# A weight stream's ring: slots taken by order of release, and four more slots in the memory values' place

**Trace summary.** How to read it: one execution, slowest core, us unless ns; L and a number is a source line. 1 busy time by engine, 2 the same in 40 slices (tenths; PEclk the granted TensorE clock), 3 DMA queues, 4 the chain that set the end, 5 groups by cost and what they waited for, 6 DMA issues and landing times.

```text
span 325.3 us, 5221 instructions; the slowest of 8 cores (319.3 to 325.5 us)
## 1 busy us (share of the span) xinstructions
PE 307.4 (94%) x1931; PEld 233.4 (72%) x1931; DVE 204.7 (63%) x416; ACT 177.9 (55%) x338; POOL 32.6 (10%) x69
## 2 busy tenths in 40 slices
PE   8799899999999999999999999999899999999871
PEld 5476388898888689999996685996455666566530
DVE  2534877864688746567669978876748676831025
ACT  3567347746663444545558773677559966631012
POOL 3002960011010200502000000000000000000000
PEclk9799999999999999999999999999999999999978
DMA  6999882330634281229486999979999999999931
GB/s 131 291 289 312 302 264 86 136 126 29 229 131 129 87 299 25 112 75 346 163 249 245 307 311 349 331 250 289 313 355 339 345 304 315 340 352 328 343 126 32
DMA packets 21574, 76.32 MB, mean 235 GB/s; under 512 B 2411, under 2 KB 2539, under 8 KB 21549
## 3 DMA queue, kind: packets, MB, share of 16 engines
q1 hardware_dynamic: 21469, 75.73, 70.6%
q0 software_dynamic: 80, 0.26, 0.3%
HBM read 75.72 MB, written 0.26 MB: 234 GB/s over the span
## 4 chain that ended last, share of the span: by engine, by line
PE 77%; DMA 12%; DVE 5%; ACT 2%; SPq 1%; issue 1%; ACTq 0%
PE bank L1546 19%; PE bank L1548 19%; PE bank L1547 19%; PE bank L1847 7%; DMA more_m<-stream 6%; PE bank L1579 5%; DMA h<-own 4%; PE bank L1590 3%; DMA raw<-stream 3%; DVE w_l L549 2%; PE bank L1916 1%; PE bank L1653 1%; PE bank L1654 1%; SPq L632 1%; PE bank L1620 1%
## 5 line engine op out<-in xcount | busy, mean ns | idle before, releaser
L549 DVE TENSOR_TENSOR w_l<-raw,w_h 128x1024 fp32r<-128x1024 f32 x42 | 51.0, 1231 | 13.2 <-ACT w_h L543 13.0
L543 ACT ACTIVATE w_h<-raw 128x1024 fp32r<-128x1024 f32 x42 | 42.9, 1049 | 4.8 <-PE bank L1548 2.7
L1546 PE MATMUL bank<-w_h,a_l 128*66 128x512 f32 x94 | 38.6, 411 | 1.4 <-DVE a_l L1338 1.2
L1547 PE MATMUL bank<-w_l,a_h 128*66 128x512 f32 x94 | 37.0, 393 | 0.0
L1548 PE MATMUL bank<-w_h,a_h 128*66 128x512 f32 x94 | 36.9, 393 | 0.0
L1546 PE MATMUL bank<-w_h,x_l 128*128 128x256 f32 x128 | 36.8, 287 | 0.0
L1548 PE MATMUL bank<-w_h,x_h 128*128 128x256 f32 x128 | 35.9, 281 | 0.0
L1547 PE MATMUL bank<-w_l,x_h 128*128 128x256 f32 x128 | 35.9, 281 | 0.0
L549 DVE TENSOR_TENSOR w_l<-more,w_h 128x1024 fp32r<-128x1024 f32 x23 | 27.7, 1220 | 8.4 <-ACT w_h L543 8.4
L1546 PE MATMUL bank<-x_h,w_l 128*128 128x512 f32 x64 | 26.6, 415 | 0.0
L1548 PE MATMUL bank<-x_h,w_h 128*128 128x512 f32 x64 | 25.4, 397 | 0.0
(11 more groups left out here) (253 smaller groups left out, 675.1 us busy)
## 6 DMA issues: line engine op xcount, KB each, us to landing
raw<-stream SPq DMA_DIRECT2D x71, 512.0 KB, 9.0
more<-stream SPq DMA_DIRECT2D x36, 512.0 KB, 11.8
more_f<-stream SPq DMA_DIRECT2D x12, 512.0 KB, 16.0
more_m<-stream SPq DMA_DIRECT2D x12, 512.0 KB, 17.6
k_s<-stream SPq DMA_DIRECT2D x4, 512.0 KB, 13.2
raw<-stream SPq DMA_DIRECT2D x6, 256.0 KB, 7.1
lg<-stream SPq DMA_DIRECT2D x2, 512.0 KB, 16.0
pr<-stream SPq DMA_DIRECT2D x2, 512.0 KB, 16.9
```

Source lines behind the costliest of these rows:

```text
L543: nc.scalar.activation(cut_slot(c)[0], entry(r), ACT.Copy).then_inc(rounded, 1)
L549: nc.vector.tensor_tensor(o_l, entry(r), o_h.bitcast(F32), ALU.subtract).then_inc(split, 1)
L1546: nc.tensor.matmul(o, sl, mh, start=start, stop=False)
L1547: nc.tensor.matmul(o, sh, ml, start=False, stop=False)
```

**Timings so far.**

| what | value |
|---|---|
| time, median of 3 runs | 329.5 us (329.34 to 331.78) |
| the profiled execution's own time | 328.01 us |
| its span in the trace (slowest core, core 1) | 325.5 us |
| spans of the 8 cores | 319.3 to 325.5 us |
| TensorE (PE) busy, core 2's page | 307.4 us, 94% |
| VectorE / ScalarE busy, core 2's page | 63% / 55% |
| moved by DMA, core 2's page | 76.32 MB, mean 235 GB/s |
| granted TensorE clock, mean of the core | 0.985 to 0.994 |

**Task.**

```python
h += W_o [ rmsnorm_A(FoX(heads A)) ; rmsnorm_B(MoBA+ALiBi(heads B)) ]   # one input projection
h += cross-attention(rmsnorm(h), rmsnorm(mem))                          # 4 heads
h += W_down( silu(causal_dwconv3(x W_g)) * (x W_u) )                    # conv gated MLP
out = rmsnorm(h) * g_final
```

```python
def memory_cross_attention(a, mem_n, w_q, w_kv, w_o):
    q = (a @ w_q).reshape(B, S, N_CROSS_HEADS, CROSS_HEAD_DIM)
    k, v = jnp.split(mem_n @ w_kv, 2, axis=-1)
    s = jnp.einsum('bshd,bmhd->bhsm', q, k) * CROSS_HEAD_DIM ** -0.5
    p = jax.nn.softmax(s, axis=-1)
    o = jnp.einsum('bhsm,bmhd->bshd', p, v).reshape(B, S, D_MODEL)
    return o @ w_o
...
def conv_glu_ffn(a, w_up, conv_w, conv_b, w_down):
    g, u = jnp.split(a @ w_up, 2, axis=-1)
    gp = jnp.pad(g, ((0, 0), (CONV_WIDTH - 1, 0), (0, 0)))
    gc = conv_b + sum(conv_w[j] * gp[:, j:j + S] for j in range(CONV_WIDTH))
    return (jax.nn.silu(gc) * u) @ w_down
```

**Change tried.** The slots of the ring are assigned anew; what is computed stays the same. Slots are chosen by the estimated order in which they come free (`free_after`: half an entry after its index for a direct one, three entries earlier for one that is cut) from the entry of the first memory values on, instead of by the distance r - n. Four slots `more_t` are added in the place of the memory values (kind T): they are open once the last projection from `x` has been done, before the memory values are written there, and each is used once. The four slots over the memory keys open in two halves (kinds G and F), the first after the first half of the cross-attention's scores. The other openings move to other entries of the stream. Two cut entries of WO come ahead of the direct ones, one cut of WO is placed a memory-key unit earlier, and the last entries of the stream come in order of use (before, the third and second from last were swapped).

```diff
--- before.py
+++ after.py
@@ -97,7 +97,9 @@
     for c in [c for c in range(5, NW) if c != k3]:
         order += {W_IN + 2: [("ms", 0)], W_IN + 3: [("ms", 1)], W_IN + 4: [("mT", 0)], W_IN + 5: [("mT", 1)]}.get(c, [])
         order.append(("w", c))
-    order[-3:-1] = order[-2:-4:-1]
+    for c in (WO0 + 3, WO0 + 1):
+        order.remove(("w", c))
+        order.insert(order.index(("w", MEMV0 + 1)) + 1, ("w", c))
     return order
 
 
@@ -125,30 +127,36 @@
 HL_ALL = 8
 HL_MORE0 = WO0 + 1
 LEAD = 7
-MORE_K, MORE_V = 4, 4
-MORE = MORE_K + MORE_V
-MORE_K0 = RPOS[("w", MEMK0 + 8)]
-MORE_V0 = RPOS[("w", WO0 + 8)]
-MORE_M = 4
-MORE_S0 = RPOS[("w", WQ0 + 6)]
-MORE_F = 4
-MORE_F0 = RPOS[("w", UP0 + 6)]
-MORE_M0 = RPOS[("w", UP0 + 12)]
-MORE_L0, MORE_P0 = MORE_M0 + MORE_M, MORE_M0 + MORE_M + 1
-SLOTS = RAW + MORE + 1 + MORE_F + MORE_M + 2
+OPENING = {("w", MEMV0): ("T", 4), ("w", WO0): ("K", 4), ("w", WO0 + 10): ("V", 4), ("w", WO0 + 14): ("S", 1), ("w", UP0 + 4): ("G", 2),
+           ("w", UP0 + 8): ("F", 2), ("w", UP0 + 13): ("M", 4), ("w", UP0 + 17): ("L", 1), ("w", UP0 + 18): ("P", 1)}
+SLOT_KIND = ["R"] * RAW + [kind for kind, n in OPENING.values() for _ in range(n)]
+SLOTS = len(SLOT_KIND)
+FIRST_OF = {kind: e for e, (kind, _) in OPENING.items()}
+
+
+def free_after(e):
+
+    if e[0] != "w":
+        return -1
+    return e[1] + 0.5 if e[1] in DIRECT else e[1] - 3
 
 
 def ring_slots():
 
     slots, uses, before = [], [], []
+    free, last = {s: s - 2 * RAW for s in range(RAW)}, {}
     n = RAW
-    for r in range(NRING):
-        n += {MORE_K0: MORE_K, MORE_V0: MORE_V, MORE_S0: 1, MORE_M0: MORE_M, MORE_L0: 1, MORE_P0: 1, MORE_F0: MORE_F}.get(r, 0)
-        slots.append(next((s for s in range(n) if s not in slots), None))
-        if slots[r] is None:
-            slots[r] = slots[r - n]
-        uses.append(slots.count(slots[r]))
-        before.append(max((q for q in range(r) if slots[q] == slots[r]), default=None))
+    for r, e in enumerate(RING):
+        for s in range(n, n + OPENING.get(e, ("", 0))[1]):
+            free[s], n = -1, s + 1
+        s = min(free, key=lambda s: (free[s], s)) if r >= RPOS[("w", MEMV0)] else r % RAW
+        before.append(last.get(s))
+        last[s] = r
+        slots.append(s)
+        uses.append(slots.count(s))
+        free[s] = free_after(e)
+        if SLOT_KIND[s] == "T":
+            del free[s]
     return slots, uses, before
 
 
@@ -310,8 +318,8 @@
         if m == KT - 1:
             pe.append(("YN",))
             ew.append(("YN",))
-        if m >= KT - 2:
-            cut_chunk(WO0 + (1, 3)[m - (KT - 2)])
+        if m >= KT - 3:
+            cut_chunk(WO0 + (1, 3, 4)[m - (KT - 3)])
     for i in range(MT):
         unit(("MV", 0, i))
         cut_chunk(WO0 + (5, 6)[i])
@@ -414,9 +422,12 @@
         with in_turn() as sbt:
             x_h, x_l = sbt("x_h", [P, KT, SEQ], F32R), sbt("x_l", [P, KT, SEQ], F32R)
         with in_turn() as sbt:
+            sbt("below_more_t", [P, 4 * CH])
+            more_t = sbt("more_t", [P, 4, CH])
+        with in_turn() as sbt:
             km_h, km_l = sbt("km_h", [P, KT, MEM], F32R), sbt("km_l", [P, KT, MEM], F32R)
             vm_h, vm_l = sbt("vm_h", [P, MT, D], F32R), sbt("vm_l", [P, MT, D], F32R)
-        more_f = sb("more_f", [P, MORE_F, CH])
+        more_f = sb("more_f", [P, 4, CH])
         g_tok, u_tok = sb("g_tok", [P, 2, 512]), sb("u_tok", [P, 2, 256])
         g_t, g_c = sb("g_t", [P, 2, 4, TOK]), sb("g_c", [P, 2, 4, OWN])
         hid_f = sb("hid_f", [P, FT, OWN])
@@ -427,11 +438,11 @@
         with in_turn() as sbt:
             k_h, k_l = sbt("k_h", [P, NPAIR, SEQ], F32R), sbt("k_l", [P, NPAIR, SEQ], F32R)
             v_h, v_l = sbt("v_h", [P, NT, GW], F32R), sbt("v_l", [P, NT, GW], F32R)
-        more = sb("more", [P, MORE, CH])
+        more = sb("more", [P, 8, CH])
 
         with in_turn() as sbt:
             m_h, m_l = sbt("m_h", [P, KT, MEM], F32R), sbt("m_l", [P, KT, MEM], F32R)
-        more_m = sb("more_m", [P, MORE_M, CH])
+        more_m = sb("more_m", [P, 4, CH])
 
 
         qx = pr[:, :, :].rearrange("p a b -> p (a b)")
@@ -524,9 +535,10 @@
         def entry(r):
 
             s = SLOT[r]
-            views = [raw[:, n, :] for n in range(RAW)] + [more[:, n, :] for n in range(MORE)] + [flat(k_s)] + \
-                    [more_f[:, n, :] for n in range(MORE_F)] + [more_m[:, n, :] for n in range(MORE_M)] + \
-                    [flat(lg), flat(pr)]
+            views = [raw[:, n, :] for n in range(RAW)] + \
+                    [more_t[:, n, :] for n in range(4)] + \
+                    [more[:, n, :] for n in range(8)] + [flat(k_s)] + [more_f[:, n, :] for n in (0, 2, 1, 3)] + \
+                    [more_m[:, n, :] for n in range(4)] + [flat(lg), flat(pr)]
             return views[s]
 
         def entry_landed(eng, r):
@@ -612,19 +624,23 @@
                         sp.wait_ge(split, SPLITS[BEFORE[r]])
                     else:
                         sp.wait_ge(used, RING[BEFORE[r]][1] + 1)
-                if r == MORE_K0:
+                if RING[r] == FIRST_OF["T"]:
+                    sp.wait_ge(used, MEMK0)
+                if RING[r] == FIRST_OF["K"]:
                     sp.wait_ge(s_done, 10)
-                if r == MORE_V0:
+                if RING[r] == FIRST_OF["V"]:
                     sp.wait_ge(y_done, 2 * NPAIR)
-                if r == MORE_S0:
+                if RING[r] == FIRST_OF["S"]:
                     sp.wait_ge(pj_free, UPOS[("MK", KT - 1)] + 1)
-                if r == MORE_M0:
+                if RING[r] == FIRST_OF["G"]:
+                    sp.wait_ge(xs_done, 1)
+                if RING[r] == FIRST_OF["F"]:
+                    sp.wait_ge(xs_done, 2)
+                if RING[r] == FIRST_OF["M"]:
                     sp.wait_ge(used, MEMV2 + 4)
-                if r == MORE_L0:
+                if RING[r] == FIRST_OF["L"]:
                     sp.wait_ge(xp_turned, 2)
-                if r == MORE_F0:
-                    sp.wait_ge(xs_done, 2)
-                if r == MORE_P0:
+                if RING[r] == FIRST_OF["P"]:
                     sp.wait_ge(ox_turned, 2)
                 if RING[r] in HALVED:
                     for e, n in ((0, 0), (1, 0), (0, 1), (2, 0), (2, 1), (1, 1)) if r == 0 else ():
```

**Forecast.** TensorE was taken to bound the kernel nearly everywhere, the stream only at its end. With the stream 4 us ahead the last waits nearly vanish: 329.5 - 5 = 324.5 us, range 322.5 to 328.5 us.

**Effect.** The kernel now needs 1.2% less time.

The changed kernel takes 325.49 us (median of 4, 323.88 to 325.62) against 329.42 us for the kernel before in the same session: ratio 0.988, 95% interval 0.9839 to 0.9921, so 3.9 us or 1.2% faster. The profiled execution took 325.6 us; its core spans are 317.3 to 322.7 us (319.3 to 325.5 us before). In the first four runs under Experiments most cores ran at a granted clock near 0.95, which set the times of those runs (medians of 332.5 to 333.3 us, 332.25 us for the kernel before), so there only cores at 0.98 or more are compared, by their spans.

The account below looks back on a forecast made before the run.

Parts of the forecast that it names:

- Faster by over 1%: Whole kernel: the outcome given chance 0.72, against 0.20 for within 1% and 0.08 for slower by over 1%.
- The place: End of the down projection, from 304 us on: the one place where TensorE waits for the stream, 0.82 and 2.61 us.
- the ceiling: Last seven entries of the down projection: could end at 311.9 instead of 318.33 us, so at most 6.4 us won.
- The clock: Waits at the end of the down projection: clock fell to a mean of 0.87, part of the 6.4 us.
- The four new slots: Stretch from 125 to 150 us: 2 MB start before 140.38 us, about 6 us at the later rate.
- The lead: From the new slots to the kernel's end: slots lost after one use, so only 3 to 5 us reaches the end.
- waits that nearly vanish: Last waits of the down projection: with the stream 4 us ahead they nearly vanish, about 5 us off the end.
- Release order: Stretch with share 0.93: slots chosen by release and the keys' place opened in halves fill its small gaps; no separate size.
- The order of the last entries: End of the stream: restored order alone should spare about an entry's landing, 1.5 us.
- The way to the slower side: Middle of the kernel: a slot's release estimated too early holds back later entries, TensorE waits, near 333 us; slower chance 0.08.

Follow-up runs that it names:

- the first four runs under Experiments: Short last entries in the kernel before and the changed one; last entries' order alone; changed kernel without four new slots: mean core spans 318.0, 317.6, 320.6, 320.1 us.

**Why the prediction was right, and where its terms were off.**

**Main cause.** The change gains 3.9 us (329.4 to 325.5) because TensorE waits less for the weight stream in the down projection, the last TensorE stage, and no longer slows its clock there. As the mean of eight cores that stage shrank from 26.65 to 23.74 us, 2.9 of the 3.3 us by which the mean span of the cores fell: its waits for entries fell from 2.98 to 1.12 us, and its last three entries, which five of the eight cores ran at a lower clock, from 5.55 to 4.68 us. With the last eight entries' transfers cut to an eighth, the kernels before and after agreed within the scatter of their means (mean core spans 318.0 and 317.6 us): what the change gains elsewhere is 0.4 us or so, if anything. Faster by over 1% was called the likeliest outcome, and 1.2% was measured, with an interval from 0.8 to 1.6%.

**The place was right, and the ceiling nearly.** The forecast read from the profile that the stream bounds the kernel only at its end, and that the end could win 6.4 us at most on the slowest core. With the short transfers the stage takes 21.76 us; the slowest core of before took 28.78 us (7.0 us above that), the mean core 4.9 us above it. The ceiling was a little low because it took 0.92 us for an entry, a quarter of a group of four with the start of the group in it; inside such a group an entry follows the last after 0.86 us.

**The clock was rightly counted in.** On the slowest core of before, behind a wait of 2.61 us, the last three entries ran at a mean granted clock of 0.72 and took 6.2 us; on the slowest core after the change they ran at 1.00 and took 4.5 us. Five of the eight cores paid this before, each some 1.7 us; after the change the last three entries take 4.5 to 5.1 us on every core, short waits included. The Trainium skill (TensorE: Matmul & The Clock Gate, "What's actually happening") says that the array has two levels of clock, 1.2 and 2.4 GHz, granted by how busy it has lately been; the trace agrees on the levels, with 0.50 over two whole microseconds behind a wait of 2.35 us on core 3, 0.72 as a mean of both levels on the slowest core, and 1.00 where the wait was gone.

**The four new slots do the most, in part where they were expected to.** The forecast had them start 2 MB before 140.4 us, in a stretch (125 to 150 us) in which the DMA engines' share was 0.43. They open when the last projection from x has been done, and that is only 1.5 us earlier than the next four entries went out before (138.7 against 140.2 us, means of eight cores). But eight entries are then issued in one go, and sixteen instead of ten are out by 160.7 us. As the mean of eight cores the share from 125 to 150 us rose from 0.43 to 0.51, and 0.5 MB more were moved there, a quarter of the 2 MB; on the slower core of each pair of neighbours more of it came from 150 to 172 us (6.3 instead of 5.5 MB). Without the four slots the ratio fell back from 0.987 to 0.995 of the time before: they are worth about 0.8%, 2.5 us.

**The lead is partly given back, and less is left than was forecast.** Once the four slots have been used they're gone. Beside the changed kernel without them, the change was 1.5 MB ahead at 172 us and 0.5 MB at 222 us (12.33 against 10.84 and 27.65 against 27.11 MB since 110 us, means of eight cores). Beside the kernel before it was 0.82 MB ahead at 222 us (27.55 against 26.73), which at the 320 to 330 GB/s of the later stretches is some 2.5 us. The forecast had 3 to 5 us of lead and waits that nearly vanish; waits of 1.12 us were left on the mean core and 2.6 us on the slowest. This is the term that was mis-sized: the gain was 3.9 us and not 5.

**Release order gave nothing that the time shows.** The forecast let slots by order of release, and the keys' place opened in halves, fill the gaps of the stretch at share 0.93 (172 to 200 us). As the mean of the cores 8.15 MB were moved there instead of 8.29, so it was not filled. With the slot filled longest ago taken instead, the kernel ran at 0.9876 of the time before (0.9845 to 0.9907), against 0.9874 (0.9837 to 0.9911) with the release order; 0.3 MB less had been moved by 222 us, so a small effect isn't ruled out. The two halves, the WO entries drawn ahead and the WO cut placed earlier weren't tried by themselves. The trace shows that the first half let two entries go out 8 us earlier, and that 0.34 MB of the lead of 0.82 MB come from the stretch behind it, 200 to 222 us; that the one caused the other is not shown.

**The order of the last entries was about rightly sized beside the lead, not alone.** The forecast gave it 1.5 us by itself. With the old swap put back in the changed kernel the ratio went from 0.9874 to 0.9918, 0.4% or 1.4 us. The two intervals overlap, but the trace shows the wait: every core then waited 0.96 to 2.05 us ahead of the last three entries, where with the whole change, on the same chip, seven of eight waited 0.36 us or less. As the only edit to the kernel before it gave 0.2%, 0.7 us, which its interval (0.9952 to 1.0007) doesn't tell from nothing, though the mean span of the cores fell by 1.8 us (322.8 to 321.0). Alone it lets the last entries come in the order in which they are wanted, but the entries ahead of them still come late (on one of the slower cores, a wait of 0.89 us for one of them).

**The way to the slower side didn't come.** Entries held back by a slot that comes free later than estimated would have shown as gaps of TensorE in the middle; in the changed kernel it is busy without a gap from 110 to 222 us on every core, and from 222 to 250 us its busy share is 92%, as before.

**What to carry to other kernels.**

When a stream and the matrix engine are both nearly full, look for the stretch in which the engine really waits, and measure its floor by shortening the transfers that feed it: here that gave the whole possible gain in one run (4.9 us on the mean core). More slots help if they let more entries be in flight when transfers are held back by slots, even for one use; but slots that vanish give part of the lead back before the end. And load the last entries in the order of their use: in the kernel before, five of eight cores paid for a wait there twice, with its own length and with 1.7 us of slower clock behind it.

**What the runs showed of the hardware.**

Waits of the same length didn't always lower the clock. In the kernel before, cores whose single longest wait was about 1.5 us are found on both sides: core 0 took 4.49 us for the last three entries (a wait of 1.47 us just ahead), core 2 took 6.18 us (1.46 us just ahead). With the old swap put back in the changed kernel, waits of up to 2.05 us just ahead of these entries left all eight cores at 4.5 us and a clock of 1.00, while behind 2.01 us core 4 of the kernel before fell to a mean of 0.72 and took 6.19 us. So the clock's loss of 1.7 us is paid by some cores and not by others at nearly the same wait; what decides it is not shown.

One core of each neighbouring pair loads ahead of the other. In the kernel before, cores 0, 3, 4 and 7 moved 26.88 to 27.16 MB from 110 to 222 us, the others 26.20 to 26.69 MB. Without the four new slots cores 0, 3, 4 and 6 moved 27.39 to 27.68 MB and spanned 317.2 to 318.8 us, cores 1, 2, 5 and 7 moved 26.64 to 26.77 MB and spanned 321.1 to 323.3 us. With the whole change on the same chip the pairs still differed from 125 to 150 us (4.6 to 5.5 against 3.1 to 3.3 MB), but by 222 us all cores had moved 27.54 to 27.83 MB. The time goes by the slowest core, so a lagging core of a pair sets it; what makes one of a pair lag was not tried.
